# Output projection, second half: third weights rounded early, lists of ScalarE and GpSimd reordered, history turned one block sooner

## What was changed

The third block's weights are rounded by ScalarE and their rest made by GpSimd in the state-space stage. In ScalarE's loop the rounding of block `d + 2` goes from the end of round `d` to its start, and the rounding of the first up weights comes one round sooner. GpSimd's list is written out in another order. The history is turned behind block 2 instead of behind block 3, and SyncE's loads of the first up weights go with it.

```diff
--- before.py
+++ after.py
@@ -2188,6 +2188,7 @@
         add_partial(3)
         fetch_partial(4)
         wf_low(7)
+        wo_low(2)
         k.front.add_partial, k.front.fetch_partial = add_partial, fetch_partial
 
     def ssm_scalar(act):
@@ -2286,6 +2287,7 @@
         mix_high(7)
         keep_halves(FIRST + 8, FIRST + 11)
         wf_high(7)
+        wo_high(2)
         keep_halves(FIRST + 11, 3 * KD)
         act.wait_ge(ssm_out, 64)
 
@@ -2564,7 +2566,7 @@
                     if d + 2 < KD:
                         sp.wait_ge(o_product, d)
                         load_wo(d + 2)
-                if d == 4:
+                if d == 3:
                     sp.wait_ge(hist_turned, 2)
                     for z in range(2):
                         load_up(0, z)
@@ -2641,7 +2643,7 @@
                             mm = pe.matmul(k.ps[:, 4 * (d % 2) + c, 0:TG], w[:, d % 3, a - 4, :], x[:, a, c * TG:c * TG + TG],
                                            start=(a == 4 and m == 0), stop=(a == KD - 1 and m == 2))
                 mm.then_inc(o_product, 1)
-                if d == 3:
+                if d == 2:
                     pe.wait_ge(hist_in, 32)
                     pe.wait_ge(k.part_kept, 3 * KD)
                     for z in range(2):
@@ -2798,6 +2800,8 @@
                 act.activation(group(k.w_up[f % 2], g), group(k.w_raw[f % 2], g), ACT.Copy).then_inc(w_upper, 1)
 
             for d in range(KD):
+                if 1 <= d < KD - 2:
+                    wo(d + 2)
                 if d == 3:
                     for z in range(2):
                         act.wait_ge(hist_turned, z + 1)
@@ -2812,12 +2816,10 @@
                     act.activation(k.h_up[A11][:, d], k.xT[:, d, 0:HT], ACT.Copy).then_inc(e_upper, 1)
                 else:
                     act.activation(k.second_up[:, :, d - 4], halves(k.xT[:, d]), ACT.Copy).then_inc(e_upper, 1)
-                if d + 2 < KD:
-                    wo(d + 2)
-                if d == 5:
+                if d == 4:
                     w_high(0, 0)
                     w_high(0, 1)
-                if d == 6:
+                if d == 5:
                     w_high(0, 2)
                     w_high(0, 3)
 
@@ -2975,21 +2977,19 @@
                     pool.wait_ge(x_again_out, 16 * KD)
                 pool.tensor_copy(k.last[:, z * NF + f, :], k.hu[:, z, SEQ:TOK + 2]).then_inc(noted, 1)
 
-            for d in range(KD):
-                if 2 <= d:
-                    wo_low(d)
-                if d == 2:
-                    k.front.add_partial(4)
-                    k.front.fetch_partial(5)
-                    k.front.add_partial(5)
-                if d == 3:
-                    k.front.add_partial(6)
-                    k.front.add_partial(7)
-                if d == 5:
-                    w_sums(0)
-                if d == 6:
-                    w_low(0, 0)
-                    w_low(0, 1)
+            k.front.add_partial(4)
+            k.front.fetch_partial(5)
+            wo_low(3)
+            k.front.add_partial(6)
+            k.front.add_partial(7)
+            wo_low(4)
+            k.front.add_partial(5)
+            wo_low(5)
+            w_sums(0)
+            wo_low(6)
+            w_low(0, 0)
+            w_low(0, 1)
+            wo_low(7)
             w_low(0, 2)
             w_low(0, 3)
             pool.wait_ge(o_product, KD)
```

## The program it belongs to

```python
x = x + jnp.concatenate([o_nsa, ssm_glu(y_ssm, p)], axis=-1) @ p['w_out']
x, conv_state = ffn_block(x, hist, p)

def ffn_block(x, hist, p):
    hu = rmsnorm(x, p['norm_ffn']) @ p['w_up']
    hp = jnp.concatenate([hist.astype(hu.dtype), hu], axis=1)
    c = lax.conv_general_dilated(hp, p['conv_w'][:, None, :], (1,), 'VALID', ...)
    a, g = jnp.split(c, 2, axis=-1)
    return x + (jax.nn.silu(a) * g) @ p['w_down'], hp[:, -(CONV_W - 1):]
```

## The kernel as it stood

| | |
|---|---|
| time before, median of 3 (lowest to highest) | 1770.79 us (1765.54 to 1775.94) |
| the profiled execution's own time | 1764.12 us |
| its span | 1762.4 us |
| mean granted TensorE clock | 0.952 |
| TensorE matmul busy | 1611.5 us, 91% |
| VectorE busy | 1169.7 us, 66% |
| GpSimd busy | 893.8 us, 51% |
| ScalarE busy | 666.3 us, 38% |

### Its profile

How to read it: one execution, slowest core, us unless ns; L and a number is a source line. 1 busy time by engine, 2 the same in 40 slices (tenths; PEclk the granted TensorE clock), 3 DMA queues, 4 the chain that set the end, 5 groups by cost and what they waited for, 6 DMA issues and landing times. The chain is left out here.

```text
span 1762.4 us, 29863 instructions
## 1 busy us (share of the span) xinstructions
PE 1611.5 (91%) x11956; PEld 1431.8 (81%) x11958; DVE 1169.7 (66%) x1662; ACT 666.3 (38%) x1103; POOL 893.8 (51%) x659
## 2 busy tenths in 40 slices
PE   7998999789989999889997899999999998889997
PEld 7998999655555554478997899999999997888997
DVE  4894167765444544066114789998999998888866
ACT  6222046545434443223234433333344435433322
POOL 2212100312222111233235588888888888999983
PEclk9999989799999999988998899999999998999998
DMA  7435445123333333573243122222222222344312
GB/s 262 100 112 170 144 165 196 44 73 104 103 120 120 95 97 144 185 193 105 76 152 108 54 72 73 73 75 77 78 74 74 74 79 92 126 141 133 97 49 97
DMA packets 141329, 194.08 MB, mean 110 GB/s; under 512 B 19691, under 2 KB 114451, under 8 KB 139089
## 3 DMA queue, kind: packets, MB, share of 16 engines
q1 hardware_dynamic: 126476, 128.27, 23.2%
q0 software_dynamic: 14064, 63.47, 10.7%
q10 hardware_dynamic: 652, 0.43, 0.1%
HBM read 152.65 MB, written 43.86 MB: 112 GB/s over the span
## 5 line engine op out<-in xcount | busy, mean ns | idle before, releaser
L2968 POOL TENSOR_TENSOR w_rest<-w_raw,w_up 128x1024 fp32r<-128x1024 f32 x88 | 212.5, 2445 | 8.8 <-ACT w_up L2798 7.2
L2664 PE MATMUL ps<-s_up,w_up 128*128 128x258 f32 x704 | 146.6, 290 | 22.1 <-DVE hu L3120 15.2
L3163 DVE SCALAR_TENSOR_TENSOR cv<-hu,ccol,cv 128x1024 f32<-128x1024 f32 x88 | 157.6, 1790 | 2.2 <-ACT cv L2843 1.4
L2961 POOL TENSOR_TENSOR w_raw<-w_raw 128x512 f32<-128x512 f32 x88 | 149.9, 1704 | 14.8 <-DMA w_raw<-in_w_up 9.6
L1577 POOL DMA_INDIRECT unit<-in_cache_kv_sel,rows x64 | 60.6, 946 | 185.3 <-PE ps L1358 97.7
L2760 PE MATMUL ps<-g_up,wd_up 128*128 128x258 f32 x616 | 131.0, 295 | 23.4 <-DVE acc L3221 10.8
L2843 ACT ACTIVATE cv<-hu,ccol 128x1032 f32<-128x1032 f32 x44 | 55.1, 1252 | 242.5 <-DVE hu L3149 242.5
L3043 POOL TENSOR_TENSOR wd_rest<-wd_raw,wd_up 128x256 fp32r<-128x256 f32 (+2 forms) x120 | 142.4, 1219 | 4.4 <-ACT wd_up L2873 2.7
L2664 PE MATMUL ps<-s_rest,w_up 128*128 128x258 f32 x704 | 143.1, 285 | 0.0
L2664 PE MATMUL ps<-s_up,w_rest 128*128 128x258 f32 x704 | 143.0, 285 | 0.0
L1673 DVE TENSOR_REDUCE top<-ps 128x1 f32<-128x384 f32 (+4 forms) x124 | 71.2, 586 | 106.9 <-PE ps L1256 63.9
(11 more groups left out here) (544 smaller groups left out, 4444.5 us busy)
## 6 DMA issues: line engine op xcount, KB each, us to landing
w_raw<-in_w_up SPq DMA_DIRECT2D x44, 512.0 KB, 4.1
g_kept<-cv SPq DMA_DIRECT2D x22, 516.0 KB, 3.1
g_raw<-g_kept SPq DMA_DIRECT2D x22, 516.0 KB, 5.0
wd_raw<-in_w_down SPq DMA_DIRECT2D x88, 128.0 KB, 2.7
unit<-in_cache_kv_win POOLq DMA_DIRECT2D x16, 512.0 KB, 3.8
x_kept<-xT SPq DMA_DIRECT2D x1, 4128.0 KB, 13.2
xs<-x_kept SPq DMA_DIRECT2D x8, 516.0 KB, 5.3
x_kept_again<-added_row SPq DMA_DIRECT2D x8, 516.0 KB, 2.9
```

Of the source, the lines that this page charges most:

```text
L2664: mm = pe.matmul(k.ps[:, bank + c, 0:HQ], ws[f % 2][:, w, a, :], xs[block][:, a, c * HQ:(c + 1) * HQ], start=(block in OPENS and a == 0 an ...
L2961: pool.tensor_tensor(raw(o), raw(a), raw(b), op).then_inc(w_sum, 1)
L2968: pool.tensor_tensor(group(k.w_rest[f % 2], g), group(k.w_raw[f % 2], g), group(k.w_up[f % 2], g).bitcast(F32), ALU.subtract).then_inc(w_s ...
L3163: dve.scalar_tensor_tensor(k.cv[:, z, 0:SEQ], hu[:, z, 1 - n:SEQ + 1 - n], w, k.cv[:, z, 0:SEQ], ALU.mult, ALU.add)
```

## Forecast, written ahead of the run

The prediction took the output projection's eight blocks (68.4 us, 20 of them TensorE idle for rounded weights) as what the change shortens: 68.4 - 48.4 - 1.5 = 18.5 us saved, 1770.8 - 18.5 = 1752.3 us, range 1745 to 1761.

## On the chip

The edit saved 0.91% of the run time.

The changed kernel takes 1755.09 us (median of 4 runs, 1746.33 to 1757.71); the kernel before, timed again beside it, 1770.17 us. The ratio is 0.9909, 95% interval 0.9888 to 0.993: about 16 us less, and between 12 and 20.

What follows compares the result with a forecast made beforehand.

Steps and rivals of the forecast that it cites:

- The main cause: Output projection's second half: 20 us of TensorE idle for rounded weights; GpSimd waits 4.03 us for a partial sum before block 3's rest.
- putting the partial sum behind other work: GpSimd's list: the 4.03 us wait for the partial's return goes behind other work, so every rest is ready for TensorE.
- readies block 2 ahead: Block 2's weights are made ready ahead of the stage; named as part of the change, with no size of its own.
- The later blocks: Blocks 6 and 7: history turned at 926 instead of 941, up weights about 15 us sooner, rests ready by 0 to 2 us.
- That the gain comes through to the end: The tail behind the eight blocks hangs on the last block's end, so what they gain should come through.
- with the granted clock near 1.0 throughout: Eight blocks: half clock comes behind TensorE idleness; after the change block 7 ends at 957 instead of 977 at full clock.
- 48.4 + 1.5: Eight blocks at 5.7 us plus 2.8 us of transposes at full clock make 48.4 us; 1.5 us allowed for short waits.
- The way to the other side: Rests 6 and 7 come late, stretched while VectorE works; idleness and half clock take the gain back: about 1771 us.

## Looking back

### Why the prediction was right in the main, and where it was off

The prediction was 1752 us, range 1745 to 1761, faster with 0.90; measured were 1755.09 us, 15 us below the kernel before by the medians and 16 by the ratio 0.9909 (0.9888 to 0.993).

**The main cause.** TensorE idled 11.6 us in the eight blocks of the output projection's second half (the stage, 68.3 us before and 54.5 after), half of it (5.97 us) before the fourth of them, block 3, and ran three blocks in part at the half clock behind such waits. Block 3 waited for the rest of its weights, which GpSimd made only after a partial sum had come back from DRAM and been added. Putting that one add behind the rest of block 4, in the kernel before, took the stage to 57.8 us and the kernel to 1756.95 us (ratio 0.9948, 0.9931 to 0.9965). Freed of that wait alone the stage gains 10.5 us, of the 13.8 that the whole change gives.

**Which edit takes it away: half right.** The prediction said that the change does it by putting the partial sum behind other work. That would be enough, but the changed kernel doesn't need it. With the add put back ahead of block 3's rest in the changed kernel, the stage took 52.4 us against 54.5 and the kernel 1753.3 us (ratio 0.9919, 0.9889 to 0.9948): nothing was lost. With the weights of block 2 done ahead of the stage, GpSimd no longer waits for ScalarE to round them in the loop before it gets to its adds; it begins these 3.9 us into the stage instead of 11.7, and the partial sum is back before block 3's weights are rounded: put back ahead, the add delayed their rest by 0.15 us. The early weights of block 2 alone, in the kernel before, cut the wait before block 3 from 5.97 to 2.0 us. What ended those 2 us was ScalarE. It rounded block 3's weights only behind a row's work, and that work came late, as VectorE had waited 2.55 us for the store of the row before. The change has it round them ahead of that row, 13.4 us into the stage instead of 17.2; that this order is what takes the 2 us away is read from the traces, for no run has it alone. No run leaves the early weights out of the changed kernel either. The prediction named "readies block 2 ahead" and gave it no share, and it took the later add for the main part; that the forecast held here all the same is in part luck.

**The later blocks: right in kind.** The prediction had the earlier turn of the history bring the up weights about 15 us sooner, so that the rests of blocks 6 and 7 come in time. GpSimd began their sums 28.4 us into the stage instead of 41.6, 13 us sooner. With the turn put back behind block 3 the stage took 58.0 us, with 5.2 us idle before block 6: the earlier turn is worth 3.5 us. It needs more of the change beside it. With the later add and the earlier turn alone TensorE idled 4.9 us before block 7, and the kernel took 1757.5 us, no less than with the later add alone (1757.0). GpSimd waited there 3.82 us for ScalarE's rounding of the up weights, which ScalarE's new order brings 4 us sooner; so the order is the likely part, but the early weights of block 2 were left out as well, and no run parts the two.

**That the gain comes through to the end: right.** Behind the stage both kernels take 785 to 787 us.

**The step that failed: "with the granted clock near 1.0 throughout".** The prediction laid all half clock to idleness. In the kernel before, block 4 ran 7.4 us at a mean clock of 0.77 though TensorE had been busy all the time, with the history's 44 narrow transposes. The same followed them in the changed kernel: block 3 took 8.7 us at 0.65 instead of 5.7. Of seven kernels in which a block stood right behind the 44 transposes, six show 7.2 to 8.7 us for it and one 5.7, each in one execution; with 2 of the 44 left, block 3 took 5.7 us at 1.00. With the 44 strewn among the matmuls of block 2 the clock fell within that block and the kernel took 1771.2 us, but there the matmuls themselves came slower, which may have lowered it. Nowhere else in the stage did the clock fall without idle time before it. So the transposes are what lowers it, as far as these executions show, in most of them and not in all. The Trainium skill states in "TensorE: Matmul & The Clock Gate", Part 4: PE-mode transpose, that the full clock doesn't engage for transposes, as they don't count as busy in the same way. The traces agree in part: the 44 transposes themselves ran at a granted clock of 1.00 in the kernel before (2.8 us), and the clock fell some 1.4 us behind them; in the changed kernel it fell in their last 0.7 us.

**The sum.** Foreseen for the stage were 48.4 + 1.5 = 49.9 us, measured 54.5. The 4.6 us are: 3.0 of half clock in block 3; 0.3 of the transposes, 3.1 us instead of 2.8; 0.3 more of waiting, 1.85 us before block 7 against the 1.5 allowed; and 0.9 at the end, where VectorE starts its last add so much behind TensorE's last matmul, being busy with the row before. Put the other way round, of the 13.8 us gained 9.75 are idle time (11.6 - 1.85) and 5.1 half clock (8.1 us too long in blocks 3, 4, 6 and 7 before, 3.0 in block 3 after), less 1.0 for the transposes and VectorE. The total missed by less, 1755.1 against 1752.3 us: by the times the change gains 15 to 16 us, by the two profiled stages 13.8, which is within the scatter of single executions.

**The way to the other side,** that the rests of blocks 6 and 7 come late and the half clock takes the gain back, came in small: TensorE waited 1.85 us for the rest of block 7, made in 2.25 us where 1.28 is its time alone, and the clock stayed at 1.00 behind it.

Open: why the block behind the transposes takes 5.7 us in one execution and 8.7 in another. Every stage here is that of one profiled execution, which took up to 7.5 us more than its kernel's median, so 1 to 3 us between two stages can be the clock's, and it stays open whether the 2.1 us between the stages of 52.4 and 54.5 us are the edit's; the intervals of the two kernels' times overlap.

### What to carry to other kernels

When a list on a helper engine makes a busy engine wait, look up both ends of the wait: a late result can be mended by moving the consumer back, or by issuing the request sooner, and where either is enough the second edit is worth nothing. A request issued sooner can stand ahead of another transfer: look at what lands later for it (a store took 5.9 us here instead of 3.6). Parts of a schedule don't add up: 10.5, 4.2 and 4.1 us of the stage for three parts alone, 8.3 for two of them together, 13.8 for all; so undo parts in the changed kernel as well as doing them alone. Count a run of transposes on TensorE with what it does to the block behind it, up to 3 us here, and keep it in one piece.

### What the runs showed of the hardware

The granted clock of TensorE can fall without any idle time: behind 44 transposes of 16 columns in 2.8 to 3.1 us, the next block of 36 matmuls took 7.2 to 8.7 us instead of 5.7, in six of seven kernels. Strewn singly between matmuls, the same transposes made a block of 26.3 us at a mean clock of 0.59.

Instructions of GpSimd and VectorE that run at the same time take longer. Two adds of 128 x 1032 took GpSimd 6.21 us in the changed kernel, where one alone takes 2.42, and VectorE's rest of 128 x 516, beside GpSimd's next add (3.38 us), took 2.88 us instead of 0.70:

```profile
924.58 0.70 DVE L3068 TENSOR_TENSOR first_rest<-xT,first_up 128x516 fp32r<-128x516 f32 x1 [2.85 <-ACT first_up L2816]
...
938.46 2.88 DVE L3068 TENSOR_TENSOR first_rest<-xT,first_up 128x516 fp32r<-128x516 f32 x1
```

The Trainium skill, "SBUF — State Buffer", section "SBUF: two separate sides", has VectorE with two SBUF inputs and GpSimd share one pair of ports when the GpSimd instruction reads SBUF too, held for a whole instruction at a time. The lengthened lines here are of that kind. VectorE's adds of a row, with one input in PSUM, took 1.22 to 1.23 us each in the stage of the changed kernel, beside GpSimd or not.
